# A two-layer encoder trunk on eight cores: layer one's norm without preparation steps inside it, layer two's state-space parameters computed in layer one's MLP

## What was changed

Eight things are changed.

1. Layer two's `params` leave the start. They are cut in two parts and stand in layer one's MLP, in front of VectorE's products 7 and 14 and ScalarE's squares 4 and 10 of the first matmul. `prm` is used in place and no longer loaded again. Layer one's `params` come first at the start; their store moves from x tile 4 to behind the last x tile.
2. No prep step and no angle stands in the norm's quarters. Steps 8 to 31 follow in a row, with angles 6 to 15 behind the even ones to 26.
3. From step 12 on, each step has one of the first fills beside it, 20 in all (16 `gu`, 4 `utok`).
4. `near` moves from GpSimd to ScalarE; the angle stores move from SyncE to ScalarE, each one issued behind the next angle.
5. Two buffers for a part's inputs in layer one, loaded a part ahead.
6. States 0, 1 and 2 and output 0 of layer one stand among and behind the 12 fills that are left; the table `fill_at` of layer one is shifted (gating from turn 5 instead of 2, pooling from 13 instead of 11, four a turn).
7. Three angle buffers instead of two; the matrix rows `Ml` are loaded in two parts (8 groups, then 24), the third angles ahead of them.
8. The zeros of unit 0 are written by VectorE.

```diff
 def fill_at(l, k):      # layer one
-    gv = {0: (0, 1, 2, 3), 1: (4, 5, 6, 7)}.get(k, range(2 * k + 4, 2 * k + 6) if 2 <= k < 6 else ())
+    gv = {1: (0, 1, 2, 3), 2: (4, 5, 6, 7)}.get(k, range(2 * k - 2, 2 * k) if 5 <= k < 9 else ())
...
 def act_first(P):
...
+                if 8 <= n < 14:
+                    act_near(P, n - 8)
...
-                act_angle(P, 6 + tt)
-                for s in steps_by(tt):
-                    act_prep(P, 0, s // 8, s % 8)
             act_zs(P, 0, 3)
-            for s in range(16, 26):
+            for s in range(8, 32):
                 act_prep(P, 0, s // 8, s % 8)
-                if s % 2 == 0:
+                if s % 2 == 0 and s <= 26:
+                    act_near(P, 2 + s // 2)
                     act_angle(P, 2 + s // 2)
...
+                if s >= 12:
+                    act_fill(P, 0, *first_fills[s - 12])
+            act_states(P, 0, 0)
+            for i in range(20, 32):
+                act_fill(P, 0, *first_fills[i])
+                if i in (21, 24):
+                    act_states(P, 0, i // 3 - 6)
+            act_output(P, 0, 0)
...
+        def act_near(P, u):
+            P.wait_ge(turn_ok, u)
+            if u >= 2:
+                P.wait_ge(a_sin, 0, u - 2)
+            P.e.activation(out=B.near[u % 2], in_=B.turn[u % 2], func=AF.Identity, bias=B.magicc[:, 0:1])
...
 def act_angle(P, u):
             P.wait_ge(a_fr, 0, u)
             if u >= 2:
                 P.wait_ge(ang_out[u % 2], 0, u - 2)
             P.e.activation(out=B.first_angs[u % 2], in_=B.near[u % 2], func=AF.Sin, scale=B.turnsc[:, u % 2:u % 2 + 1])
+            if u >= 1:
+                act_angle_out(P, u - 1)
...
 def dve_first(P):
             for tt in range(4):
                 dve_rms(P, 0, 0, tt, B.s_rms[0])
-                dve_angle(P, 6 + tt)
-                for s in steps_by(tt):
-                    dve_prep(P, 0, s // 8, s % 8)
-            for s in range(16, 32):
+            for s in range(8, 32):
                 dve_prep(P, 0, s // 8, s % 8)
                 if s % 2 == 0 and s <= 26:
                     dve_angle(P, 2 + s // 2)
...
 dve_program, first matmul of layer one's MLP
+                        if l + 1 < DEPTH and g in (7, 14):
+                            dve_params(P, l + 1, g // 14)
 act_program, the same place
+                        if l + 1 < DEPTH and g in (4, 10):
+                            act_params(P, l + 1, g // 10)
...
 sp_program
-                if n == 4:
+                if n == 16:
                     P.wait_ge(a_pw, 0)
                     sp.dma_start(out=prm_d[0], in_=B.prm)
...
-                    if u < 14:
+                    if u < 13:
                         P.wait_ge(s_p, l, u)
-                        sp_angles(P, l, u + 2)
+                        sp_angles(P, l, u + 3)
```

More of the change, by code:

```diff
@@ L438, in emit_program @@
         rho_in = flag("rho_in", 16)
[L439 to L440 removed]
+        ang_in = [flag(f"ang_in{i}", 16) for i in range(3)]
         s_x = flag("s_x")
@@ L1905, in pool_program @@
             pool_mix_inputs(P, 0)
-            for u in range(12, 16):
+            for u in range(8, 16):
                 pool_angle(P, u)
@@ L1922, in pool_program @@
                     join(P, "pool", ("zs", l))
-                else:
-                    P.wait_ge(p_mm, 0, "zs", 15)
-                for d in range(2):
-                    for v in range(2):
-                        pool.memset(B.Pp[d][v][:, :, 1:2] if d == 0 else B.Pp[d][v][:, :, 256:257], 0.0)
-                pool.drain().then_inc(s_pool.sem, s_pool.mark(l, "zeros"))
                 for k in range(16):
@@ L1989, in pool_angle, with pool_iota @@
                 tx.then_inc(turn_ok.sem, turn_ok.mark(u) if g == 3 else turn_ok.mark(u, g))
-            P.wait_ge(turn_ok, u)
-            P.e.tensor_scalar(out=B.near[u % 2], in0=B.turn[u % 2], scalar1=MAGIC, scalar2=None, op0=ALU.add).then_inc(near_ok.sem, near_ok.mark(u))
+        def pool_iota(P, l):
+            P.e.iota(B.iot_i.bitcast(I32), pattern=[[1, 256]], base=0, channel_multiplier=0).then_inc(a_pool.sem, a_pool.mark("iota", l))
         def pool_pads(P, l):
@@ L2071, in sp_yg, with sp_mix_rows @@
             P.e.dma_start(out=B.ygT[:, j], in_=yg_d[j * 8:(j + 1) * 8].rearrange("g h i k -> (g h) i k")).then_inc(yg_in[j].sem, yg_in[j].mark(l))
+        def sp_mix_rows(P, l, part, g0, g1):
+            for j in range(8):
+                P.e.dma_start(out=B.Ml[j * 16:(j + 1) * 16, g0:g1].rearrange("h g (i x) -> h g i x", i=8), in_=k_d[l, g0:g1, :, 7 - j:15 - j, :].rearrange("g h i x -> h g i x")).then_inc(ml_in.sem, ml_in.mark(l, part, j))
         def sp_save(P, l, tt):
```

250 lines of the change are left out of this document (130 added, 120 removed).

## The program it belongs to

```python
cond = silu(c)
for l in range(2):
    sh1, sc1, g1, sh2, sc2, g2 = split(cond @ ada_w[l] + ada_b[l], 6)
    h = rmsnorm(x, norm1_g[l]) * (1 + sc1) + sh1          # x: 2048 x 1024
    zp, zs, zr, zg, zm = split(h @ w_in[l])               # 512, 512, 512, 512, 1024 columns
    ya = pool_mixer(zp); yd = gmlp_mixer(zm); yc = rglru_mixer(zr, zg)
    yb = ssm_mixer(zs)      # diagonal complex state-space model: 32 groups, 64 states, both directions
    merged = sum_k sigmoid(h @ w_gate[l] + b_gate)_k * (y_k @ w_branch[l, k])
    x = x + g1 * (merged @ w_out[l])
    h2 = rmsnorm(x, norm2_g[l]) * (1 + sc2) + sh2
    x = x + g2 * (relu(h2 @ w_ff1[l]) ** 2 @ w_ff2[l])
return rmsnorm(x, final_g)
```

## Where the time went without the edit

| | us |
|---|---|
| runs | 3039.17, 3046.71, 3234.66 |
| median | 3046.71 |
| the profiled execution | 3031.59 |
| its span, slowest core (5) | 3030.0 |
| spans of the 8 cores | 3002.9 to 3030.0 |
| PE / DVE / ACT / POOL busy | 2513.9 / 1604.1 / 1190.3 / 375.8 |

### Profiler output for the unedited kernel

One profiled execution on the slowest core, in us unless ns is written; L12 is line 12 of the kernel. 1 busy time (PEld: TensorE's weight loads), 2 busy tenths in 40 slices (PEclk: granted clock), 3 DMA queues, 4 the chain that ended last, 5 costly groups with the idle time before them and its releaser, 6 DMA issues.

```text
span 3030.0 us, 36167 instructions; the slowest of 8 cores (3002.9 to 3030.0 us)
## 1 busy us (share of the span) xinstructions
PE 2513.9 (83%) x11853; PEld 1138.9 (38%) x11853; DVE 1604.1 (53%) x2055; ACT 1190.3 (39%) x1650; POOL 375.8 (12%) x574
## 2 busy tenths in 40 slices
PE   2455878899989979989797779889899979999983
PEld 1222444333433424334343244433334424444432
DVE  3576476667754436474645357466776433333323
ACT  3553545655631132343124444566663131221203
POOL 1544010122223100000001001000000000000000
PEclk8677879999999979999998888989999989999996
DMA  5835464254455543534636764313323334334422
GB/s 155 276 78 142 108 172 107 70 151 135 122 149 161 140 94 76 117 69 88 118 60 143 160 141 126 81 42 68 68 35 83 80 83 79 74 63 77 84 37 109
DMA packets 173366, 319.69 MB, mean 106 GB/s; under 512 B 43576, under 2 KB 95616, under 8 KB 167040
## 3 DMA queue, kind: packets, MB, share of 16 engines
q0 software_dynamic: 62720, 159.68, 27.1%
q1 hardware_dynamic: 110464, 157.69, 17.4%
HBM read 359.93 MB, written 70.35 MB: 142 GB/s over the span
## 4 chain that ended last, share of the span: by engine, by line
PE 61%; DVE 14%; ACT 7%; DMA 7%; issue 6%; SPq 3%; POOL 1%; DVEq 0%; ACTq 0%; POOLq 0%
PE ps L915 15%; PE ps L833 12%; PE ps L926 10%; PE ps L849 5%; PE ps L817 4%; PE ps L882 3%; PE ps L803 2%; DVE arena L1348 2%; PE ps L678 2%; PE ps L682 2%; DVE arena L1466 2%; ACT arena L971 1%; DVE arena L1604 1%; DMA angscr<-arena 1%; DMA arena<-angscr 1%
## 5 line engine op out<-in xcount | busy, mean ns | idle before, releaser
L926 PE MATMUL ps<-arena 128*128 128x512 bf16 x2048 | 466.7, 389 | 34.7 <-DVE arena L1827 34.6
L833 PE MATMUL ps<-arena 128*128 128x512 bf16 x2048 | 492.5, 383 | 1.2 <-DMA arena<-wbr 1.2
L915 PE MATMUL ps<-arena 128*128 128x512 bf16 x2048 | 449.0, 381 | 16.7 <-ACT arena L971 16.7
L1305 ACT ACTIVATE arena<-ps 128x512 f32<-128x512 f32 x256 | 153.6, 600 | 444.2 <-PE ps L915 440.8
L1816 DVE SCALAR_TENSOR_TENSOR arena<-ps,arena 128x512 bf16<-128x512 f32 x256 | 177.2, 692 | 274.1 <-ACT arena L1305 274.1
L926 PEld LDWEIGHTS ps<-arena 128*128 128x128 bf16 x2048 | 202.3, 99 | 290.9 <-issue 65.3
L1175 ACT ACTIVATE arena<-ps,arena 128x512 f32<-128x512 f32 x256 | 175.7, 691 | 335.1 <-PE ps L833 334.7
L915 PEld LDWEIGHTS ps<-arena 128*128 128x128 bf16 x2048 | 199.5, 98 | 266.0 <-issue 26.4
L833 PEld LDWEIGHTS ps<-arena 128*128 128x128 bf16 x2048 | 198.5, 98 | 265.8 <-issue 38.7
L849 PE MATMUL ps<-arena 128*128 128x512 bf16 x1024 | 265.3, 381 | 0.0
L1633 DVE SCALAR_TENSOR_TENSOR arena<-arena,ps 128x512 f32<-128x512 f32 x192 | 131.7, 686 | 236.5 <-PE ps L849 200.4
(11 more groups left out here) (225 smaller groups left out, 3324.3 us busy)
## 6 DMA issues: line engine op xcount, KB each, us to landing
arena<-adaw POOLq DMA_DIRECT2D x160, 256.0 KB, 4.1
arena<-wff POOLq DMA_DIRECT2D x32, 1024.0 KB, 9.7
arena<-wff POOLq DMA_DIRECT2D x64, 512.0 KB, 7.1
xscr<-arena SPq DMA_DIRECT2D x8, 2048.0 KB, 17.2
arena<-angscr SPq DMA_DIRECT2D x128, 128.0 KB, 4.2
arena<-wgate POOLq DMA_DIRECT2D x64, 256.0 KB, 3.9
arena<-xscr SPq DMA_DIRECT2D x16, 1024.0 KB, 7.3
arena<-win POOLq DMA_DIRECT2D x8, 1024.0 KB, 16.0
```

The source lines that it names most:

```text
L833: mm = pe.matmul(gate_bank(t), lhsT=B.wgb[w % 2][:, kc, :], rhs=B.hT[:, kc, tt * 512:(tt + 1) * 512], start=kc == 0, stop=kc == 7)
L915: mm = pe.matmul(banks[2 + g % 3], lhsT=B.w1b[fi % 2][:, kc, fc % 4 * 128:(fc % 4 + 1) * 128], rhs=B.h2[:, kc, t2 * 512:(t2 + 1) * 512], s ...
L926: mm = pe.matmul(banks[5 + o % 2], lhsT=B.w2b[di % 3][:, fc, :], rhs=B.f1[:, fc, t2 * 512:(t2 + 1) * 512], start=fc == 0, stop=fc == 15)
L1305: act.activation(out=B.fsq[g % 2], in_=banks[2 + g % 3], func=AF.Square).then_inc(f_act.sem, f_act.mark(l, g))
```

## Timing with the edit

Change in run time: -1.2%.

| | before | changed |
|---|---|---|
| median of the timed runs | 3048.95 us | 3010.56 us |
| the profiled execution | 3031.59 us | 3007.91 us |
| median span of the 8 cores | 3021.7 us | 2997.8 us |

The ratio is 0.988, 95% interval [0.9844, 0.9917]: 1.2% less time, between 25 and 48 us, so within two per cent, to which the prediction gave 0.61. In one execution of each kernel (3234.66 and 3299.86 us) the cores of one die ran at a lower granted clock; the medians above hold these two, the ratio leaves them out. The forecast was 2992 for the median, 54.5 us less.

What follows compares the result with a forecast made beforehand. TensorE was busy 83% of the span, unevenly: S1 waits for loads, S2 is VectorE's, S3 has VectorE waiting, partly for fills. -34 + 17.5 - 39.4 + 10.4 - 9 = -54.5 us, so 2992 for the median, range 2952 to 3032.

Steps and rivals of the forecast that it cites:

- S1: Start to the first norm, where layer one's scale and shift are ready, 137.4 us before: forecast 103.4, 34 us less.
- S2: From the first norm to the last preparation step on VectorE, 147.2 us before: forecast 164.7, 17.5 us more.
- the rival "more": Whole 2968: loads alone set S1, zs copies run at 2.4 GHz, small rest of S3 halves; chance 0.36.
- The 8 us added for GpSimd and ScalarE: In S2: GpSimd's turns slowing VectorE some 4, ScalarE's work per step pair some 3, hand-overs 1; bounds 0 and 47.
- The ring: Rival in S2: ScalarE and TensorE set the steps, 47 us bound instead of 8; whole 3025, chance 0.16.
- S3: From the last preparation step until tile 2 of the merge can start, 205.4 us before: forecast 166, 39.4 us less.
- MLP of layer one: First 15 groups, now holding layer two's parameters: three TensorE stalls of 3.4, 2.7 and 4.35, 10.4 us more.
- The bound of 18: Upper bound on the 10.4 us in layer one's MLP, as a pause is followed by some us at the lower clock.
- Layer two's mix: Unit 2's 19.55 us wait for angles goes as they precede the matrix rows; net 9 us less, bounds 0 to 15.
- The likeliest case: The sum of the five terms as it stands, 40 to 61 us less for the whole; chance 0.42.
- the case of less (0 to 40): Whole only 0 to 40 us less, with ScalarE and TensorE setting the pace of the steps; chance 0.16.
- The slower case: Rival, whole 3056: angle stores on ScalarE take 11.6 us, 63 lost in S1 and S2 against 54.5; chance 0.06.

## Looking back

### Why the prediction was right, and where it was not

**S1 (-34, measured -21).** On core 1 the kernel matmuls came at 109.12, not 99. Two steps of the working failed. The first is the loads: tile 15 was to land at 84 by the mean rate, and landed at 92.1, as its issue waits for tile 12's transposes. Behind tile 12's copies ScalarE then has 16.5 us of its own work in a row (copies, a square, roundings, sines; 87.22 to 103.75 in the run with the stores on SyncE, with one gap of 0.25), which the sum doesn't hold; it is why the kernel matmuls came at 103.51 even there. The second is the wait of 5.54 us for the store of angle 2, 9.7 us long and not the 6.5 of the earlier trace rows, with the copies of tile 15 behind the waiting sine; that run takes 5 us off S1. The pace was not the forecast one either: two angles one store apart. Angle 4 is on VectorE at 95.31, close to 94.7, by luck: no store held it up before, its rounding stood on ScalarE behind the copies of tile 12 and a square. Some 3 us more are that core 5, on which I read 137.4, was above the cores' median of 133.9. The Trainium skill ("DMA: Bandwidth & Descriptors", Queues, rings and completion order) has the queues served in turns, by which the stores on a queue of their own would not stand behind the x tiles. In this stage they landed in 7.3, 7.7 and 9.7 us on ScalarE's queue and in 9.3, 8.0 and 11.6 on SyncE's wherever large transfers ran beside them, far from the 2 us of a store alone; the measurement decides.

**S2 (+17.5, measured +6).** The wait ahead of the seventh angle is there, with its cause (the run with the rounding first removes 6.0 us), but 7.23 instead of 10.8 us: the norm was done at +54 and not +63, since the last eight zs copies came one per 1.73 us, TensorE's full clock, which was the condition of the rival "more". The 8 us added for GpSimd and ScalarE were 3.5: from angle 6 at 170.57 to 266.46 are 95.9 us, against 92.4 without any. The ring is excluded: behind the seventh angle no wait of VectorE up to the last step is over 0.5 us. On the port, the Trainium skill ("SBUF — State Buffer", Who interferes with whom) speaks of the later instruction waiting out the other whole, by which I had put 2 us per angle on the removed roundings. Ten angles would make 20 us; with the rounding on GpSimd VectorE was 4.8 us busier in S2 (120.2 against 115.4), so the rows' mild price was the right one.

**S3 (-39.4, measured -28; on the two profiled cores -30.4).** Every wait was named in its place, and each was too small: unit 0 at +5.4 (4.5), unit 2 7.27 (5), unit 3 17.84 (16), and the rest 32 instead of 27 us, as three waits of 3 to 6 us for states and outputs appear. The large term, the fills moved beside the steps, is shown at 20 us by the run that puts 14 of them back.

**MLP of layer one (+10.4).** The three stalls came within 0.4 us each. What was mis-sized is their price, 16.4 us: the granted clock was lower with them (0.79 against 0.87 in that stretch). The bound of 18 had this in it; the value did not.

**Not in the sum: the landings in the MLP.** Beside the parameters this stretch is 5 to 10 us longer than before (447.4 against 436.9 and 442.4), and ScalarE waits some 40 us in it for angle stores instead of 30 and 35. The second profile of before shows that part of it is scatter. What the other part is stays open: the cores may be closer together after the change (9 to 18 us apart at the MLP's start in the twelve profiles with it, 27 and 16 in the two before), and all load the same weights then, but that is only argued, and the ranges overlap. That much of the exposure came from standing behind 15 small stores is shown: with the order turned round the stretch is 27 us shorter, and 23 us of waits are left.

**Layer two's mix (-9, measured -3 to -5).** The wait of unit 2 went. But 19.55 us was the core shown; over the eight cores it was 12.1 to 19.5 with a median of 14.5, and unit 3 then waited 8.27, so the step "they now go ahead" was right and its size was one core's.

**The whole.** -54.5 was forecast. The spans' median moved by 24 to 28 us, the timed median by 38, with 25 to 48 by the interval. The likeliest case (40 to 61 less) holds only at the interval's upper end, and the case of less (0 to 40) had been given to another mechanism, the ring, which did not happen. It was a sum of five terms of the right sign, of which four were too favourable (S1 and S3 by about a third, the MLP by a third, the mix by half) and one, S2, 11 us too dear. The slower case fell: its condition, stores of 11 us or more, was nearly met once (9.7), not as a rule.

### What to carry to other kernels

When a path is followed through an in-order queue, write down for the last wanted instruction everything that stands ahead of it in that queue and what each of those waits for; a buffer's store issued "one later" to save its engine a wait moves that wait onto whatever stands behind. A piece of side work is free up to the slack of the loop around it; what sticks out costs more than its own length (stalls of 11 us cost 16 here), so cut it to size. When an edit is undone to learn its price, undo it in every queue: an order left over elsewhere brings waits of its own. Small stores ahead of a store that someone waits for cost more than their bytes: order a queue by who waits.

### What the runs showed of the hardware

- 15 stores of 4 KB took SyncE 23.87 us to issue in one place and 6.99 in another (both in the MLP of layer one, before and after the move). In the first, two single issues took 6.48 and 5.48 us and the DMA engines' busy share was 1.06 (1192 to 1204); in the second each took 0.43 at a share of 0.22. The issuing itself was held up beside full DMA engines.
- Stage lengths repeat within 1 to 2.5 us between executions in the first 440 us of the program, while the time of the whole scatters by some 30 us (3029.6 to 3063.8 for the kernel before). With edits of 5 us it is the stage that answers, not the time.
